# Pooled operands from the accumulator, two accumulators for four groups, heads turned later

**Profiler page.** One profiled execution on the slowest core, in us unless ns is written; L12 is line 12 of the kernel. 1 busy time (PEld: TensorE's weight loads), 2 busy tenths in 40 slices (PEclk: granted clock), 3 DMA queues, 4 the chain that ended last, 5 costly groups with the idle time before them and its releaser, 6 DMA issues.

```text
span 2525.3 us, 41303 instructions
## 1 busy us (share of the span) xinstructions
PE 2398.0 (95%) x15423; PEld 2137.8 (85%) x15423; DVE 1387.1 (55%) x2101; ACT 1061.9 (42%) x1908; POOL 397.2 (16%) x350
## 2 busy tenths in 40 slices
PE   5899999998999999998989999999999989999998
PEld 4677877786799899886868999999878779999987
DVE  5896677224465245457754666643334445766621
ACT  5545864334344233233444333332455555333322
POOL 0000444800410100100121211100100001211100
PEclk8899999999999999997989999999999989999999
DMA  8464332332333353331201333323422112233332
GB/s 279 135 215 118 101 92 75 91 100 66 101 95 93 97 135 91 100 108 48 60 18 49 94 88 91 91 86 92 119 63 65 51 48 80 84 90 91 89 92 94
DMA packets 409385, 238.36 MB, mean 94 GB/s; under 512 B 11338, under 2 KB 400301, under 8 KB 409285
## 3 DMA queue, kind: packets, MB, share of 16 engines
q1 hardware_dynamic: 400453, 202.24, 28.9%
q0 software_dynamic: 8224, 32.61, 3.8%
q10 hardware_dynamic: 608, 2.16, 0.2%
HBM read 234.53 MB, written 5.00 MB: 95 GB/s over the span
## 4 chain that ended last, share of the span: by engine, by line
PE 82%; DVE 6%; ACT 5%; issue 3%; DMA 3%; POOL 0%; SPq 0%; DVEq 0%; ACTq 0%; POOLq 0%
PE PS L507 61%; PE PS L2034 5%; PE PS L1821 3%; DMA w_raw<-in_w_in_dram 1%; DVE ada_acc L617 1%; PE PS L2165 1%; PE PS L2070 1%; ACT w_hi L428 1%; PE PS L1836 1%; PE PS L1780 1%; PE PS L2112 1%; DVE w_lo L434 1%; PE PS L1900 1%; PE PS L1936 1%; DMA w_ada<-in_w_ada_dram 1%
## 5 line engine op out<-in xcount | busy, mean ns | idle before, releaser
L434 DVE TENSOR_TENSOR w_lo<-w_raw,w_hi 128x1024 fp32r<-128x1024 f32 (+1 forms) x376 | 475.1, 1264 | 636.0 <-ACT w_hi L428 634.7
L507 PE MATMUL PS<-op_hi,w_hi 128*128 128x264 f32 (+4 forms) x2456 | 608.1, 311 | 18.7 <-DVE w_lo L434 8.7
L507 PE MATMUL PS<-op_lo,w_hi 128*128 128x264 f32 (+4 forms) x2456 | 605.6, 310 | 0.0
L507 PE MATMUL PS<-op_hi,w_lo 128*128 128x264 f32 (+4 forms) x2456 | 604.3, 310 | 0.0
L428 ACT ACTIVATE w_hi<-w_raw 128x1024 fp32r<-128x1024 f32 (+1 forms) x376 | 382.6, 1018 | 312.3 <-PE PS L507 261.6
L507 PEld LDWEIGHTS PS<-op_hi,w_hi 128*128 128x128 f32 (+1 forms) x2456 | 400.5, 189 | 51.7 <-DVE w_lo L434 12.7
L507 PEld LDWEIGHTS PS<-op_hi,w_lo 128*128 128x128 f32 (+1 forms) x2456 | 400.3, 189 | 24.8 <-issue 1.0
L507 PEld LDWEIGHTS PS<-op_lo,w_hi 128*128 128x128 f32 (+1 forms) x2456 | 398.9, 189 | 23.3 <-issue 1.4
L507 PE MATMUL PS<-ff_hi,w_lo 128*128 128x512 f32 (+1 forms) x784 | 240.3, 343 | 0.0
L507 PE MATMUL PS<-ff_hi,w_hi 128*128 128x512 f32 (+1 forms) x784 | 239.9, 342 | 0.0
L507 PE MATMUL PS<-ff_lo,w_hi 128*128 128x512 f32 (+1 forms) x784 | 239.9, 342 | 0.0
(11 more groups left out here) (486 smaller groups left out, 3843.7 us busy)
## 6 DMA issues: line engine op xcount, KB each, us to landing
w_raw<-in_w_up_dram SPq DMA_DIRECT2D x120, 512.0 KB, 3.8
w_raw<-in_w_in_dram SPq DMA_DIRECT2D x64, 512.0 KB, 4.1
w_raw<-in_w_down_dram SPq DMA_DIRECT2D x64, 512.0 KB, 4.0
w_ada<-in_w_ada_dram POOLq DMA_DIRECT2D x12, 2048.0 KB, 10.2
decay<-sums_scratch SPq DMA_DIRECT2D x16, 512.0 KB, 5.3
w_raw<-in_w_branch_ssd_dram SPq DMA_DIRECT2D x16, 512.0 KB, 3.9
w_raw<-in_w_in_a_dram SPq DMA_DIRECT2D x16, 512.0 KB, 3.8
w_raw<-in_w_kv_b_dram SPq DMA_DIRECT2D x16, 512.0 KB, 3.8
```

The lines of the kernel that those rows point to most:

```text
L434: dve.tensor_tensor(wlo[slot][:, 0:ks, :], wraw[slot][:, 0:ks, :], whi[slot][:, 0:ks, :].bitcast(F32), ALU.subtract).then_inc(sem("w_split ...
L507: last = pe.matmul(a[0:l.cols, h, 0:cn], w[slot][:, k, 0:l.cols], x[:, kk, c0:c0 + cn], start=(j == 0 and k == 0 and w is whi and x is l.h ...
```

**Timings so far.**

- median time: 2519.63 us
- profiled execution, its own time: 2527.07 us
- its span: 2525.3 us
- mean granted TensorE clock: 0.972 of full speed
- PE busy: 2398.0 us (95%)
- DVE busy: 1387.1 us (55%)
- ACT busy: 1061.9 us (42%)
- POOL busy: 397.2 us (16%)
- chain that ended last, PE's share: 82%

**Reference program.**

```python
def causal_multiscale_pool(u, pool_w, pool_scale):
    ...
    pooled = jnp.stack(outs, axis=2).astype(u.dtype)
    y = jnp.einsum('blgc,gcd->blgd', pooled, pool_w).reshape(b, seq, POOL_WIDTH)
    return y * pool_scale

    # in hybrid_mixer
    y_pool = causal_multiscale_pool(u_pool, pool_w, pool_scale) @ w_branch_pool

    # in the last layer of second_block
    kv = rms_norm(h, kv_norm_g) @ w_kv_b
    k1, k2, vb = jnp.split(kv, [N_HEADS * B_HEAD_DIM, 2 * N_HEADS * B_HEAD_DIM], axis=-1)
    ...
    # in diff_attention, per head
    a = attn_map(q1b, k1) - lam * attn_map(q2b, k2)
    o = jnp.einsum('bhqs,bshd->bqhd', a.astype(vb.dtype), vb)
    ...
    o = rms_norm(o, sub_g) * (1.0 - lam_init)
    return o.reshape(B, Tp, N_HEADS * B_V_DIM) @ w_o
```

**Patch.** In the pooled layer ScalarE writes the high part of the operand straight from the accumulator, scaled, and VectorE makes the low part from the accumulator too; the copy in `et` is gone, and `evacuated` is now counted up by VectorE. The splits of that layer's weights take two k-tiles instead of eight. In the second attention the groups 0 to 3 of `qkv` alternate between banks 0-1 and 2-3. `turn_head` and the copies that belong to it stand behind the batch's group instead of ahead of the batch's first logits.

```diff
@@ -1293,18 +1293,14 @@
             for g in range(KD):
                 l = L["pw"]
                 act.wait_ge(sem("units_done"), l.U0 + g + 1)
-                if g >= 2:
-                    act.wait_ge(sem("pw_ready"), g - 1)
-                act.activation(et[g % 2][:, 0:S], acc_view(l, g % 2), ACT.Copy,
-                               scale=pcol("pool_scale", g)).then_inc(sem("evacuated"), 1)
-                act.wait_ge(sem("evacuated"), l.G0 + g + 3)
-                act.activation(PHh[:, g, :], et[g % 2][:, 0:S], ACT.Copy).then_inc(sem("pw_hi"), 1)
-                split_hi(act, l, g // 2, g % 2, 0)
+                act.activation(PHh[:, g, :], acc_view(l, g % 2), ACT.Copy, scale=pcol("pool_scale", g)).then_inc(
+                    sem("pw_hi"), 1)
+                split_hi(act, l, g // 2, g % 2, 0, 2 if g < 6 else 8)
 
             def mixed_hi(g, t, par):
                 act.wait_ge(sem("added"), t * 2 + (ADDED["bp"] + par + 3))
                 act.activation(tile_of(MXh, g), tile_of(zT, g), ACT.Copy).then_inc(sem("mixed_hi"), 1)
-            act.wait_ge(sem("pw_ready"), KD)
+            act.wait_ge(sem("evacuated"), L["pw"].G0 + KD + 2)
             evac_loop(act, L["bp"], branch_evac("bp"), mixed_hi)
             act.activation(HH[:, :, META - 2:META], modc[:, 24:32].unsqueeze(2).to_broadcast([P, KD, 2]), ACT.Copy)
             resid_hi(act, "n1", L["out"], mlp_gain, META)
@@ -1515,7 +1511,8 @@
                 l = L["qkv"]
                 j, n, hd = qkv_tile(g)
                 act.wait_ge(sem("units_done"), l.U0 + g + 1)
-                src = PS[:, 0:2, 0:TH]
+                b = 2 * (g % 2) if g < 4 else 0
+                src = PS[:, b:b + 2, 0:TH]
                 if n is None:
                     act.activation(halves((sqt if hd else rs)[:, :]), src, ACT.Copy).then_inc(sem("evacuated"), 1)
                 else:
@@ -1632,15 +1629,15 @@
                     act.wait_ge(sem("hn_var"), 11)
                     act.activation(o_var[:, 20:30], o_var[:, 20:30], ACT.Sqrt).then_inc(sem("hn_std"), 1)
                 for b in range(4):
-                    if j == 2 and b:
-                        head_out(b - 1)
-                    if not more and b in (1, 2):
-                        head_hi(3 + b)
                     exps(j, b, 0)
                     if more:
                         project_out(6 + 6 * j + b)
                     else:
                         part_splitB(b)
+                    if j == 2 and b:
+                        head_out(b - 1)
+                    if not more and b in (1, 2):
+                        head_hi(3 + b)
                     if b >= 2:
                         heads_out(j, b - 2)
                     exps(j, b, 1)
@@ -1793,7 +1790,7 @@
             products(pe, L["gates"], None)
             products(pe, L["bs"], "y_ready")
             products(pe, L["pw"], "pooled_ready")
-            products(pe, L["bp"], "pw_ready")
+            products(pe, L["bp"], ("evacuated", L["pw"].G0 + 2))
             products(pe, L["out"], "mixed_ready")
             products(pe, L["up0"], "n1_ready", mid=lambda: norm_sum(pe, "n1", META, 7))
             products(pe, L["down0"], "up0_ready")
@@ -2024,14 +2021,15 @@
                 _, n, _ = qkv_tile(g)
                 hi, lo, base = (HH, HL, NORM["n5"][1]) if n is None or n < 2 else (QHh, QHl, NORM["n6"][1])
                 slot = (l.U0 + g) % 2
-                pe.wait_ge(sem("evacuated"), l.G0 + g + 2)
+                b = 2 * (g % 2) if g < 4 else 0
+                pe.wait_ge(sem("evacuated"), l.G0 + g + (1 if 1 <= g <= 4 else 2))
                 pe.wait_ge(sem("w_split"), l.U0 + g + 3)
                 for k in range(KD):
                     if g < 4:
                         pe.wait_ge(sem("norm_ready"), KD * base + k + 1)
                     for w, x in ((whi, hi), (whi, lo), (wlo, hi)):
                         for h in range(2):
-                            last = pe.matmul(PS[:, h, 0:TH], w[slot][:, k, :], x[:, k, h * TH:(h + 1) * TH],
+                            last = pe.matmul(PS[:, b + h, 0:TH], w[slot][:, k, :], x[:, k, h * TH:(h + 1) * TH],
                                              start=(k == 0 and w is whi and x is hi),
                                              stop=(k == KD - 1 and w is wlo))
                 last.then_inc(sem("units_done"), 1)
@@ -2193,15 +2191,15 @@
                 if j:
                     heads(j - 1, 3)
                 for b in range(4):
-                    if j == 2 and b:
-                        turn_head(b - 1)
-                    if not more and b in (1, 2):
-                        turn_head(3 + b)
                     logitsB(j, b, 0)
                     if more:
                         project(6 + 6 * j + b)
                     else:
                         partB(b)
+                    if j == 2 and b:
+                        turn_head(b - 1)
+                    if not more and b in (1, 2):
+                        turn_head(3 + b)
                     logitsB(j, b, 1)
                     if b >= 2:
                         heads(j, b - 2)
@@ -2391,9 +2389,10 @@
             post_loop(dve, L["bs"], after=pooled_lo)
             for g in range(KD):
                 dve.wait_ge(sem("pw_hi"), g + 1)
-                dve.tensor_tensor(PHl[:, g, :], et[g % 2][:, 0:S], PHh[:, g, :].bitcast(F32), ALU.subtract).then_inc(
-                    sem("pw_ready"), 1)
-                split_lo(dve, L["pw"], g // 2, g % 2, 0)
+                dve.scalar_tensor_tensor(PHl[:, g, :], acc_view(L["pw"], g % 2), pcol("pool_scale", g),
+                                         PHh[:, g, :].bitcast(F32), ALU.mult, ALU.subtract).then_inc(
+                                             sem("evacuated"), 1)
+                split_lo(dve, L["pw"], g // 2, g % 2, 0, 2 if g < 6 else 8)
 
             def mixed_lo(g, t, par):
                 dve.wait_ge(sem("mixed_hi"), t * 2 + par + 1)
```

**Predicted.** TensorE was taken to bound the kernel; gains of 7 + 3.5 + 7 + 4.5 = 22 us, about 20 us after other waits, off 2519.6 us gave 2500 us, range 2492 to 2509.

**Outcome.** Change in run time: -0.42%.

The changed kernel takes 2513.41 us (median of 17 runs, 2505.57 to 2517.65), the kernel before in the same series 2521.83 us (17 runs, 2517.90 to 2530.59). The ratio is 0.9958, with a 95% interval of 0.9949 to 0.9967: 10.6 us less (0.0042 x 2521.83), between 8.3 and 12.9 us. About half of the 20 us that were forecast.

The account below looks back on a forecast made before the run.

Parts of the forecast that it names:

- the pooled branch: Pooled layer: without the second copy and with narrower splits, the next weight load starts 9 us after the first copy, not 16: 7 us.
- The kernel is bound by TensorE, and only its waits can be won: Whole kernel: TensorE is busy in almost all of the span, so the change helps only where it waits, in three places.
- The removed wait of batch 1: Second attention: TensorE no longer waits 4.25 and 3.87 us for ScalarE's value copies before turning a head; gains 7 and 4.5 us.
- the clock that was counted in: Turned heads: work after the removed waits runs at full clock, 1.9 + 0.8 us at the first, 1 us at the second.
- the turns behind the group are hidden: Second attention: a head turned behind the group instead of ahead of it has its wait for ScalarE's value copies hidden.
- Step 3 loses 0.5 us to VectorE's low part of the head: Second turned-head wait: VectorE's low part now stands between the group and its addition, taking 0.5 us off that gain.
- The pair of groups: Pooled layer: two groups were estimated at 3.5 to 4 us, with the accumulator held longer because VectorE reads after ScalarE.
- Two accumulators for four groups: First groups of the second attention: waits of about 2.3 and 1.3 us for the one accumulator's evacuation both go, 3.5 us.
- A little comes back as other waits: Whole kernel: a little of the summed 22 us returns as other waits, leaving about 20 us.

**Why the prediction missed.**

**Main cause.** A turned head is a finished head that TensorE transposes and ScalarE copies out. The change moved the turns of three batches in step 2 and of two in step 3 behind the batch's group of 48 (in step 3, 24) products, but the wait that this removes stood ahead of batch 1 only. With batch 1 alone moved, step 2 took 65.4 us and the kernel 2504.1 us (0.9934 of the kernel before); with all of them moved, step 2 took 70.4 us and the kernel 2513.4 us (0.9958); with none moved and the rest of the change kept, 72.8 us and 2517.0 us (0.9979). The later batches gave back 5 of the 7 us that batch 1 had won in step 2. The second cause is the pooled branch, which brought 4.6 us of the 7 that were forecast.

**Point by point.**

- *The kernel is bound by TensorE, and only its waits can be won.* Right: TensorE's busy time moved by 1.5 us of 2398, and each gain was a wait that went.
- *The removed wait of batch 1, 4.25 us in step 2 and 3.87 us in step 3, with a full clock behind it: 7 and 4.5 us.* Right in mechanism and size for batch 1: alone, it shortened the two steps from 72.2 and 88.2 us to 65.4 and 83.7 us, by 6.8 and 4.5 us. Step 2 then ran at a granted clock of 1.00 instead of 0.95, so the clock that was counted in came too. The whole kernel with this turn alone, at 2504.1 us, lies inside the 2492 to 2509 us that were forecast.
- *That the turns behind the group are hidden.* This is the step that failed. It was reasoned for the batch with the wait; the turns of the other batches were moved along, and what that costs in step 2 was put at nothing. In step 2 the turned head of batches 2 and 3 and the value products of the pair use the same banks and partly the same columns of PSUM, so the program lets the value products wait until ScalarE has copied the head out. Ahead of the logits, the turn and the copy were over before the group ended. Behind it, the copy queued after the evacuation and the split, and the products waited 1.18 us in batch 2 and 0.96 us in batch 3. The turn itself (0.8 us) was on the path in both; the one of batch 3 had stood in a hole of 2.3 us in which TensorE waited for ScalarE's probabilities. With that hole empty, the logits behind it took 2.13 us instead of 1.16 and the group of batch 3 took 7.34 us instead of 6.05. From the group of batch 2 to the group of batch 3 it was 16.4 us instead of 13.4 (turn 0.8, wait 1.18, slower logits 0.97), and from there to the end of the step 13.3 us instead of 10.3 (turn 0.8, wait 0.96, slower group 1.29); from the group of batch 1 to that of batch 2 it was 1.0 us less, since one turn had left that stretch. That makes the 5 us. With ScalarE's copy put ahead of the split, 0.94 us of the wait went and the interval was 15.5 us.
- *Step 3 loses 0.5 us to VectorE's low part of the head.* Too small. Behind the group of batch 2 the value products waited 1.09 us for VectorE's low part, which came behind a copy that also had to wait. Both turns moved, step 3 measured 85.5, 87.5, 87.7 and 88.5 us in four traces (88.2 and 88.7 us with none moved), so at most 3 us were won of the 4.5.
- *The pooled branch, 7 us.* The mechanism held and the term was too large: 4.1 to 5.8 us in the traces, 4.6 us in that of the changed kernel. The pair of groups, estimated at 3.5 to 4 us, measured 3.57. But the estimate let the whole stretch run at that pace, and its first step stayed at 2.8 to 3.8 us. Two things are in that. The weights of the first two groups are split at full width in the layer ahead, where the change does not reach: with these splits narrow as well the first step was 2.0 us, the load came 9.2 us after the first high part, and the stage took 17.9 us instead of 19.0 to 20.2. And the clock: with full splits the load came after 10.0 us where the first products ran at full clock and after 11.3 us where they did not, against the 9 us that were estimated and 16.0 us before. The stretch was also miscounted. It holds five scaled copies and not six groups; at 3.5 to 4 us for a pair, six groups would have been 10.5 to 12 us and not 9.
- *Two accumulators for four groups, 3.5 us.* Right: 3.9 us, 31.2 to 27.3 us from the first product to the head sums, and the same 27.3 us in all six traces with this part. No run takes this part out alone.
- *A little comes back as other waits.* 2 us were set aside for it; in the trace of the changed kernel the turns alone gave back 7 of their 11.5.

With the terms as the trace of the changed kernel has them, the sum is 4.6 + 3.9 + 4.6 = 13.1 us; step 0 adds 0.7 us and the slower clock in the 192 products behind the pooled layer takes 1.6 us, which makes 12.2 of the 12.3 us between the two spans. The times give 10.6 us (8.3 to 12.9), and 2 us are within what one execution differs from the next by.

The rule of the banks is one that the Trainium skill states (PSUM — Partial Sum Buffer, PSUM bank collisions raise a hardware error): TensorE's write and another engine's access must not meet in one bank, and the hardware does not arbitrate or stall. The trace agrees as far as it can: the wait stands in the program, and the products start 0.14 us after ScalarE's copy ends (1986.55 to 1986.69 us). No run here shows a collision.

On the clock the Trainium skill says (TensorE: Matmul & The Clock Gate, HAM oscillation — how this bites in real kernels) that the array drops to the low level in a wait and that the next stretch of work starts slow. The traces agree: a group of 48 products took 7.94 us behind the wait of 4.25 us and 6.05 us at that place without it. The wait alone does not settle it: behind 3.04 and 3.06 us of waiting the same 192 products took 45.4 us in one trace and 43.8 us in another.

**What to carry to other kernels.**

A reordering that is applied to several places of a loop has to be priced at each of them: list for every moved instruction the hole it stood in, and who waits for its result. The turn of 0.8 us cost nothing in its hole, and moved next to a long group it was on the path, together with every copy that stands between it and its consumer in another engine's queue. When a stage is sped up, look at what its first step still waits for, as that may be prepared in the stage ahead.

**What the runs showed of the hardware.**

- **A quarter of a split, nearly the same time.** VectorE's subtraction on 128x256 elements took 1.41 us while GpSimd's addition ran (610.88 to 612.16 us) and 0.41 us alone. At full width it took 1.57 us there. The Trainium skill says that VectorE and GpSimd share a port pair in SBUF under an exclusive lock, which is no split of bandwidth (Trainium Architecture — The Big Picture, What this means for kernel authors). The trace agrees: the small subtraction ended 0.28 us after GpSimd's addition, and the full one of 128x1024 elements, begun beside the same addition, 1.08 us after it, against 1.23 us for a full one alone. One place of the program shows this.
- **Executions differ by the clock.** The 27 runs of the kernel before on one chip lie between 2515.5 us (mean granted clock 0.979) and 2531.4 us (0.969), and the time follows the clock. The same 192 products take 43.8 us in three traces and 45.4 us in four, with either version of the pooled layer among both. One trace therefore cannot assign 1.6 us of such a stage to a change; the stage's wait times can.
